# GpSimd's low half of a weight slab as one instruction of 1024 columns or as two of 512

## The chip, the cores and the metric

The kernel runs on one core of a Trainium2 chip. A core has TensorE (matmuls, PE in the profile), VectorE (DVE), ScalarE (ACT), GpSimd (POOL) and SyncE (SP, which here only issues transfers). The metric is the device time of one execution in microseconds; the lower the better. All inputs lie in the chip's main memory at the start and all outputs must be there at the end.

## The reference, cut to what matters

One trunk layer is applied to 128 context tokens and 512 latent tokens, in float32, with D = 1024 and a feed-forward width of 2816:

```python
mod = silu(cond) @ w_mod + b_mod                         # shift, scale, gate for 3 sub-layers
h = rms_norm(x, norm_pre[0]) * (1 + sc1) + sh1
x = x + 0.5 * g1 * rms_norm(swiglu(h, ffn_w_in[0], ffn_w_out[0]), norm_post[0])
h = rms_norm(x, norm_pre[1]) * (1 + sc2) + sh2
x = x + g2 * rms_norm(mixer(h, ...), norm_post[1])       # Fourier mixing and a gated linear scan
h = rms_norm(x, norm_pre[2]) * (1 + sc3) + sh3
x = x + 0.5 * g3 * rms_norm(swiglu(h, ffn_w_in[1], ffn_w_out[1]), norm_post[2])

def swiglu(h, w_in, w_out):
    g, u = split(h @ w_in, 2)
    return (silu(g) * u) @ w_out
```

The change touches the product `(silu(g) * u) @ w_out` of both feed-forwards (2816 x 1024 weights each). In the code it is called the output projection.

## The kernel before, in words

All 640 tokens are treated together, as five tiles of 128. A matmul in full float32 is replaced by three in the format fp32r. Every operand is split in two, x = hi + lo, where hi is x rounded to fp32r and lo is the rest, and TensorE adds hi·hi, hi·lo and lo·hi.

**Weights.** They come in slabs of 128 partitions x 1024 columns (512 KB). SP issues the load of a slab into a buffer (`W_in`), in the output projections as two transfers of 256 KB (line 423), once TensorE has finished the slab that held the buffer before. ScalarE makes the high half with a copy that rounds (`next_hi`, line 1203, `W_hi`). It does so when TensorE has finished an earlier slab (`after_slab`). GpSimd then makes the low half, `W_lo = W_in - W_hi` (`subtract`, line 536), in place of `W_in`. In the output projections 13 of the 88 slabs, the list `LO_DVE`, have their low half made by VectorE instead (line 1832). TensorE waits for a low half in `slab_ready`, and always for the whole slab: the semaphore `lo_done` is raised by the last instruction of a slab.

**Output projection.** The hidden values have 22 tiles of 128 features. A slab holds two feature tiles of `w_out` for 512 of the 1024 output columns, so there are 11 slabs for each half of the columns, 22 in all. They are passed twice: stage `out0A` for token tiles 0, 1 and 2 (18 matmuls of 512 columns per slab, lines 622 to 624), then `out0B` for tiles 3 and 4 (12 per slab). `out1A` and `out1B` are the same for the second feed-forward. Slab m below is the m-th of such a stage, from 0.

**The hidden values' split.** It goes on during the first eleven slabs of `out0A` and `out1A`. ScalarE rounds a hidden tile into `Mlo` (`whole_high`, line 1335; the names hi and lo are exchanged for the hidden values): tiles 2m + 6 and 2m + 7 after slab m, right behind the high half of a weight slab. VectorE subtracts (`whole_low`, line 1965): `Mhi = M - Mlo`, 128 x 640, with both inputs in SBUF. TensorE waits before slab m of this block until the tiles 0 to 2m + 1 are split:

```python
if grp == 0 and blk == 0:
    pe.wait_ge(sem(ready[0]), ready[1] + k + 2)     # k = 2 * (m % 11)
```

**Beside `out0B`** the tokens 0 to 2 of the next sub-layer are prepared: VectorE sums two norms (line 1789, one column), ScalarE takes the root, VectorE updates the residual (line 1796, 1024 columns, two SBUF inputs), ScalarE scales it (lines 1280 and 1287), TensorE transposes, VectorE and ScalarE modulate and split. VectorE's slabs of `LO_DVE` stand at fixed places in this chain, written out by hand in `first_group`.

**Order.** Each engine's program is written out by hand. No scheduler moves anything. Engines meet only in semaphores. GpSimd's loop runs over all slabs in the order of their first use, and `step` sets into how many instructions a slab's eight blocks of 128 columns are cut: 4 instructions of 256 columns in the scan heads and the first gates, else 2 of 512.

Of the kernel before, what the change touches and what calls it, by code (L numbers as in the profile page):

```python
# [12 lines left out]
FT = DFF // P  # L13
# [52 lines left out]
EARLY_GATES = 3  # L66
# [18 lines left out]
def plan():  # L85


    base, buf, free, order, need, fresh = {}, [], [], [], [], []
    held, landed = {}, {}
    for name, count, ring, again in STAGES:  # L90
        base[name] = len(buf)
        for n in range(count):
            i = len(buf)
            s = ring[n % len(ring)]
            buf.append(s)
            if again:
                free.append(None)
                order.append(order[i - count])
                need.append(None)
            else:  # L100
                free.append(held.get(s, -1))
                if name in SEVENTHS:
                    order.append(None)
                else:
                    order.append(len(fresh))
                    fresh.append(i)
                two_loads = name[:2] in ("vu", "wo") or name[:3] == "out" or (name == "merge" and MERGE[n][0] == "br")
                landed[s] = landed.get(s, 0) + (32 if two_loads else 16)
                need.append(landed[s])
            held[s] = i  # L110
    base["end"] = len(buf)


    half = FT // 2
    for f in ("0", "1"):
        free[base[f"out{f}A"] + 3] = base[f"out{f}A"] - 1
        free[base[f"out{f}B"] + 1] = base[f"out{f}A"] + half + 5
        free[base[f"out{f}B"] + 2] = base[f"out{f}A"] + half + 9
    for n, k in ((0, 11), (2, 14), (4, 17), (6, 21), (7, 21)):
        free[base["vuA"] + n] = base["out0B"] + half + k // 2  # L120
    branch = base["merge"] + MERGE.index(("br", 3))
    for n, after in ((0, branch), (1, branch), (2, branch), (6, base["woA"] - 1), (7, base["woA"] - 1)):
        free[base["woA"] + n] = after
    for n, after in ((0, base["woA"]), (1, base["woA"] + 1)) + tuple((n, base["in1A"] - 1) for n in (5, 6, 7)):
        free[base["in1A"] + n] = after
    free[base["in0s"]] = 4
    free[base["in1s"]] = base["in1A"] - 1
    return base, buf, free, order, need, fresh


def hybrid_step_kernel(nc, x_prompt, x_sample, state_hgrn, c, c_ctx, w_mod, b_mod, norm_pre, norm_post,
                       ffn_w_in, ffn_w_out, w_in, w_four, hgrn_gain, w_hgrn, w_out, lb_logits,
                       t_const, t_dft, t_mask, y_prompt, y_sample, new_state):
    BASE, BUF, FREE, ORDER, NEED, FRESH = plan()

    FIRST_LO = [(0, 0), (1, 0), (2, 0), (0, 1), (1, 1), (2, 1)]
    LO_DVE = [BASE["out0B"] + m for m in (3, 7, 10, 13, 17)]
# [76 lines left out]
    for name, count, _, _ in STAGES:  # L214
        W += [FIXED[s] if s < 6 else EXTRA if s == 11 else SEVENTH if s == 12 else KEPT[name][s - 6] for s in BUF[len(W):len(W) + count]]
# [95 lines left out]
    def sem(name):  # L311
        if name not in sems:
            sems[name] = nc.alloc_semaphore(name)
        return sems[name]
# [69 lines left out]
    def seven_slabs(f, p):  # L384
        i = BASE[SEVENTHS[f]] + 2 * p
        return i, W[i], W[i + 1]
# [145 lines left out]
    @block.gpsimd  # L532
    def _(pool):
        def subtract(i, k0, k1):
            hi, lo, full = W[i]
            return nc.gpsimd.tensor_tensor(lo[:, k0:k1, :], full[:, k0:k1, :], hi[:, k0:k1, :].bitcast(fp32),  # L536
                                           ALU.subtract)

        for i, half in FIRST_LO:
            pool.wait_ge(hi_done, i + 1)  # L540
            if half == 0 and i:
                pool.wait_ge(sem("h0_ready"), (1, KT // 2)[i - 1])
            subtract(i, 4 * half, 4 * half + 4).then_inc(sem("first_lo"), 1)
        def low(hi, lo, full):
            return nc.gpsimd.tensor_tensor(lo, full, hi.bitcast(fp32), ALU.subtract)  # L545

        def token_lows(f):
            for n, x in enumerate((T2, T1, T4)):
                pool.wait_ge(sem("t_hi"), 3 * f + n + 1)
                low(*(y[:, :, :] for y in x)).then_inc(sem("t_lo"), 1)  # L550

        def seven_low(f, p):

            _, gate, value = seven_slabs(f, p)
            s1, _, s4 = S_AT[p]
            p += f * SEVEN
            pool.wait_ge(sem("s_made"), 4 * p + 3)
            pool.wait_ge(sem("seven_hi"), 7 * p + 1)
            low(*(x[:, 0:KH, :] for x in gate)).then_inc(sem("seven_lo"), 1)
            pool.wait_ge(sem("seven_hi"), 7 * p + 4)  # L560
            low(*(x[:, :, :] for x in s1)).then_inc(sem("seven_lo"), 1)
            pool.wait_ge(sem("seven_hi"), 7 * p + 5)
            low(*(x[:, 0:KH, :] for x in value)).then_inc(sem("seven_lo"), 1)
            pool.wait_ge(sem("seven_hi"), 7 * p + 6)
            low(*(x[:, KH:KT, :] for x in value)).then_inc(sem("seven_lo"), 1)
            pool.wait_ge(sem("seven_hi"), 7 * p + 7)
            low(*(x[:, :, :] for x in s4)).then_inc(sem("seven_lo"), 1)

        for n, i in enumerate(FRESH):
            if n < 3 or i in LO_DVE:  # L570
                continue
            if i in (6, BASE["out1A"]):
                token_lows(int(i != 6))
            if i in (BASE["out0A"], BASE["out1A"]):
                for p in range(SEVEN):
                    seven_low(int(i == BASE["out1A"]), p)
            step = 2 if BASE["heads"] <= i < BASE["merge"] + 2 * EARLY_GATES else 4
            pool.wait_ge(hi_done, n + 1)
            for k in range(0, KT, step):
                m = subtract(i, k, k + step)  # L580
            m.then_inc(lo_done, 1)

    @block.tensor
    def _(pe):
# [230 lines left out]
        b11, b21, b22 = quadrant(H, 0, KH, 0, HALF), quadrant(H, KH, KT, 0, HALF), quadrant(H, KH, KT, HALF, T)  # L815
        def seven_products(f, p):
            _, gate, value = seven_slabs(f, p)
            s1, s2, s4 = S_AT[p]
            x, y, z, v = seven_banks(f, p)
# [373 lines left out]
    def _(act):  # L1193
# [230 lines left out]
        def value_highs(f, p):  # L1424

            i, _, value = seven_slabs(f, p)
            s1, s2, s4 = S_AT[p]
            p += f * SEVEN
            act.wait_ge(sem("s_made"), 4 * p + 2)
            A(s2[0][:, :, :], s2[2][:, :, :], ACT.Copy).then_inc(sem("seven_hi"), 1)  # L1430
            A(s1[0][:, :, :], s1[2][:, :, :], ACT.Copy).then_inc(sem("seven_hi"), 1)  # L1431
            act.wait_ge(sem("s_made"), 4 * p + 3)
            A(value[0][:, 0:KH, :], value[2][:, 0:KH, :], ACT.Copy).then_inc(sem("seven_hi"), 1)
            act.wait_ge(raw_full[BUF[i + 1]], NEED[i + 1])
            A(value[0][:, KH:KT, :], value[2][:, KH:KT, :], ACT.Copy).then_inc(sem("seven_hi"), 1)
            act.wait_ge(sem("s_made"), 4 * p + 4)
            A(s4[0][:, :, :], s4[2][:, :, :], ACT.Copy).then_inc(sem("seven_hi"), 1)
# [925 lines left out]
```

## Time and profile before

| | us |
|---|---|
| median of 3 runs (1403.04 to 1404.62) | 1403.21 |
| the profiled execution | 1403.82 |
| its span, first to last instruction | 1401.9 |
| TensorE busy | 1380.4 (98%) |
| GpSimd busy | 716.1 (51%) |
| VectorE busy | 722.6 (52%) |
| ScalarE busy | 578.3 (41%) |

The granted clock of TensorE was 0.999 of full speed over the span. The profile is one execution, so durations and waits read from it belong to the 1403.82 us. A row of a timeline names start, length, engine, line, instruction, tiles and count. In square brackets is the time in which the engine was idle just before and what ended it. `out0A` begins at 345.85 us, `out0B` with its own slabs at about 436 us, `out1A` at 1246.08 us.

### The profile page before, as it was taken

The numbers are of one execution on the slowest core, as the hardware profiler recorded it, in microseconds if no ns is written. First come the engines' busy times: TensorE is split into PE (matmuls) and PEld (weight loads), VectorE is DVE, ScalarE is ACT, GpSimd is POOL, SyncE is SP. The second block draws the span as 40 slices with busy tenths as digits, with TensorE's granted clock in tenths as the row PEclk, the third lists the DMA queues.
The fourth block names the chain that finished last, engine by engine and source line by source line (L and its number), as shares of the span: only waits on it lengthen the run. The fifth ranks groups of instructions, "written<-read, shape, count | busy, mean of one in ns | idle before, by whom it ended". The sixth has DMA issues, their size and how long they took to land.

```text
span 1401.9 us, 23454 instructions
## 1 busy us (share of the span) xinstructions
PE 1380.4 (98%) x9561; PEld 1261.6 (90%) x9561; DVE 722.6 (52%) x1086; ACT 578.3 (41%) x933; POOL 716.1 (51%) x528
## 2 busy tenths in 40 slices
PE   6999999999999999999999999999999999999998
PEld 5799898999888888999999999988999999988886
DVE  5726565766712431478776312235567666676033
ACT  5233333444534663244445222257243443355243
POOL 1465545465865672324223433542466655668653
PEclk9999999999999999999999999999999999999999
DMA  9756676233535651212112222333122223334465
GB/s 347 258 156 221 216 234 210 61 92 90 173 127 166 194 174 49 61 54 62 53 41 65 76 76 76 106 105 105 32 75 84 81 78 91 91 104 153 135 195 181
DMA packets 215294, 173.34 MB, mean 124 GB/s; under 512 B 6472, under 2 KB 175636, under 8 KB 215060
## 3 DMA queue, kind: packets, MB, share of 16 engines
q1 hardware_dynamic: 212448, 170.61, 39.1%
q8 instruction: 76, 1.25, 0.4%
q10 hardware_dynamic: 2740, 1.24, 0.3%
q14 instruction: 30, 0.25, 0.1%
HBM read 168.65 MB, written 3.17 MB: 123 GB/s over the span
## 4 chain that ended last, share of the span: by engine, by line
PE 91%; DVE 2%; ACT 2%; DMA 1%; issue 1%; POOL 1%; SPq 1%; ACTq 0%; DVEq 0%; POOLq 0%
PE PP L805 31%; PE PP L603 27%; PE PP L622 9%; PE PP L624 9%; PE PP L623 9%; PE PP L661 2%; DMA W_in<-in_ffn_w_in 1%; PE PP L869 1%; PE PP L995 1%; PE PP L647 1%; POOL W_lo L536 1%; PE PP L1011 1%; DVE XTOK L1796 0%; ACT W_hi L1203 0%; ACT YB L1280 0%
## 5 line engine op out<-in xcount | busy, mean ns | idle before, releaser
L536 POOL TENSOR_TENSOR W_lo<-W_in,W_hi 128x512 fp32r<-128x512 f32 (+1 forms) x308 | 386.3, 1280 | 448.2 <-ACT W_hi L1203 440.8
L545 POOL TENSOR_TENSOR W_lo<-W_in,W_hi 128x512 fp32r<-128x512 f32 x108 | 169.6, 1584 | 190.4 <-ACT S_hi L1430 186.3
L1203 ACT ACTIVATE W_hi<-W_in 128x1024 fp32r<-128x1024 f32 x145 | 153.0, 1056 | 220.6 <-PE PP L624 116.3
L622 PE MATMUL PP<-W_hi,Mlo 128*128 128x512 f32 x440 | 172.5, 392 | 2.3 <-POOL W_lo L536 1.9
L624 PE MATMUL PP<-W_hi,Mhi 128*128 128x512 f32 x440 | 171.3, 389 | 0.0
L623 PE MATMUL PP<-W_lo,Mlo 128*128 128x512 f32 x440 | 171.3, 389 | 0.0
L603 PE MATMUL PP<-Hhi,W_hi 128*128 128x320 f32 (+2 forms) x640 | 154.1, 316 | 0.0
L603 PE MATMUL PP<-Hlo,W_hi 128*128 128x320 f32 (+2 forms) x640 | 149.6, 309 | 0.0
L603 PE MATMUL PP<-Hhi,W_lo 128*128 128x320 f32 (+2 forms) x640 | 149.6, 309 | 0.0
L805 PE MATMUL PP<-Hhi,W_hi 128*128 128x320 f32 x432 | 134.9, 312 | 0.5 <-DVE TT L1989 0.5
L805 PE MATMUL PP<-Hhi,W_lo 128*128 128x320 f32 x432 | 133.5, 309 | 0.0
L805 PE MATMUL PP<-Hlo,W_hi 128*128 128x320 f32 x432 | 133.4, 309 | 0.0
L603 PEld LDWEIGHTS PP<-Hhi,W_hi 128*128 128x128 f32 x640 | 106.6, 188 | 4.7 <-issue 3.5
L545 POOL TENSOR_TENSOR S_lo<-S_in,S_hi 128x512 fp32r<-128x512 f32 x72 | 108.1, 1502 | 3.4 <-ACT S_hi L1431 3.4
L603 PEld LDWEIGHTS PP<-Hlo,W_hi 128*128 128x128 f32 x640 | 108.1, 188 | 0.0
L603 PEld LDWEIGHTS PP<-Hhi,W_lo 128*128 128x128 f32 x640 | 108.0, 188 | 0.0
L622 PEld LDWEIGHTS PP<-W_hi,Mlo 128*128 128x128 f32 x440 | 82.6, 188 | 22.0 <-issue 2.3
L624 PEld LDWEIGHTS PP<-W_hi,Mhi 128*128 128x128 f32 x440 | 82.6, 188 | 17.4
L623 PEld LDWEIGHTS PP<-W_lo,Mlo 128*128 128x128 f32 x440 | 82.6, 188 | 16.9
L805 PEld LDWEIGHTS PP<-Hhi,W_hi 128*128 128x128 f32 x432 | 81.1, 188 | 10.0 <-issue 9.1
L805 PE MATMUL PP<-T_hi,S_hi 128*128 128x320 f32 x288 | 89.0, 309 | 0.0
L805 PE MATMUL PP<-T_lo,S_hi 128*128 128x320 f32 x288 | 89.0, 309 | 0.0
(280 smaller groups left out, 2966.3 us busy)
## 6 DMA issues: line engine op xcount, KB each, us to landing
W_in<-in_ffn_w_out SPq DMA_DIRECT2D x176, 256.0 KB, 3.3
W_in<-in_ffn_w_in SPq DMA_DIRECT2D x83, 512.0 KB, 4.5
modl<-in_w_mod SPq DMA_DIRECT2D x14, 2048.0 KB, 8.1
W_in<-in_w_in SPq DMA_DIRECT2D x32, 512.0 KB, 3.8
modw<-in_w_mod SPq DMA_DIRECT2D x4, 2048.0 KB, 14.1
HL<-g_rows SPq DMA_DIRECT2D x6, 512.0 KB, 6.2
V_in<-in_w_in SPq DMA_DIRECT2D x10, 256.0 KB, 4.1
O_in<-in_w_out SPq DMA_DIRECT2D x10, 256.0 KB, 6.2
```

Of the source, the lines that this page charges most:

```text
L536: return nc.gpsimd.tensor_tensor(lo[:, k0:k1, :], full[:, k0:k1, :], hi[:, k0:k1, :].bitcast(fp32), ALU.subtract)
L545: return nc.gpsimd.tensor_tensor(lo, full, hi.bitcast(fp32), ALU.subtract)
L603: m = mm(out[:, 0:c1 - c0], w[:, k, :], src[:, c0:c1], start=lead and n == 0 and a == 0, stop=tail and n == len(x) - 1 and a == 2)
L622: mm(out, xh, wh, start=lead and kk == 0, stop=False)
L623: mm(out, xh, wl, start=False, stop=False)
L624: m = mm(out, xl, wh, start=False, stop=tail and kk == 1)
L647: return nc.tensor.transpose(out, in_, ident[0:k, 0:k])
L661: m = mm(PP[3][32 * q:32 * q + 32, 0, :], S2[:, k, 30 - 2 * i:62 - 2 * i], w[:, k, :], start=first and k < 4, stop=k >= 4, skip_group_chec ...
L805: m = mm(out, wk[:, k, :], xk[:, k, :], start=not add and k == 0 and a == 0, stop=k == KH - 1 and a == 2, skip_group_check=add)
L869: m = mm(PP[n][:, half, 0:HALF], w[:, k, :], src[:, half * HALF:(half + 1) * HALF], start=k == 0 and a == 0, stop=k == KT - 1 and a == 2)
L995: m = mm(near(pair_of(hd, lev))[32 * q:32 * q + 32, ch, :], KX[lev % 2][:, at:at + 32], queries, start=True, stop=True)
L1203: A(W[i][0], W[i][2], ACT.Copy).then_inc(hi_done, 1)
```

## The change

The low halves of the four output projection stages are cut by 8 blocks, which is one instruction of 1024 columns, in place of 4. `WHOLE_LO` lists those slabs. The slabs of `LO_DVE` are passed over before `step` is read and stay with VectorE. So 75 slabs change. The waits and the semaphore's place are the same.

```diff
     BASE, BUF, FREE, ORDER, NEED, FRESH = plan()
+
+    WHOLE_LO = [BASE[stage] + m for stage in ("out0A", "out0B", "out1A", "out1B") for m in range(FT)]
...
-            step = 2 if BASE["heads"] <= i < BASE["merge"] + 2 * EARLY_GATES else 4
+            step = 2 if BASE["heads"] <= i < BASE["merge"] + 2 * EARLY_GATES else 8 if i in WHOLE_LO else 4
             pool.wait_ge(hi_done, n + 1)
             for k in range(0, KT, step):
                 m = subtract(i, k, k + step)
             m.then_inc(lo_done, 1)
```

On GpSimd, at the turn from the last feed-forward input slab (line 545) to slabs 0 to 5 of `out0A`, there stands before (W0 to W3 are slab buffers, x2 is two instructions in a row):

```order
L545 TENSOR_TENSOR S_lo0_144<-S_in0_145,S_hi0_143 128x512
L536 TENSOR_TENSOR W1_lo_78<-W1_in_79,W1_hi_77 128x512 x2
L536 TENSOR_TENSOR W2_lo_81<-W2_in_82,W2_hi_80 128x512 x2
L536 TENSOR_TENSOR W0_lo_75<-W0_in_76,W0_hi_74 128x512 x2
L536 TENSOR_TENSOR W3_lo_84<-W3_in_85,W3_hi_83 128x4x128 x2
L536 TENSOR_TENSOR W1_lo_78<-W1_in_79,W1_hi_77 128x512 x2
L536 TENSOR_TENSOR W2_lo_81<-W2_in_82,W2_hi_80 128x512 x2
```

And at the same place after (all lines behind the new one are numbered two higher):

```order
L547 TENSOR_TENSOR S_lo0_144<-S_in0_145,S_hi0_143 128x512
L538 TENSOR_TENSOR W1_lo_78<-W1_in_79,W1_hi_77 128x1024
L538 TENSOR_TENSOR W2_lo_81<-W2_in_82,W2_hi_80 128x1024
L538 TENSOR_TENSOR W0_lo_75<-W0_in_76,W0_hi_74 128x1024
L538 TENSOR_TENSOR W3_lo_84<-W3_in_85,W3_hi_83 128x8x128
L538 TENSOR_TENSOR W1_lo_78<-W1_in_79,W1_hi_77 128x1024
L538 TENSOR_TENSOR W2_lo_81<-W2_in_82,W2_hi_80 128x1024
```

Each pair has become one instruction. Nothing has changed its place, and the other four engines' programs are the same instruction for instruction.

## Rows read from the trace of the kernel before

**Rows 1.** Page, part 1: busy us, share of the span, instructions.

```profile
PE 1380.4 (98%) x9561; PEld 1261.6 (90%) x9561; DVE 722.6 (52%) x1086; ACT 578.3 (41%) x933; POOL 716.1 (51%) x528
```

**Rows 2.** TensorE's waits: for whom, us in total, times, longest us.

```profile
PE PP L622 <- POOL W_lo L536: 1.9, 3, 0.7
...
PE PP L622 <- DVE W_lo L1832: 0.3, 1, 0.3
```

**Rows 3.** Timeline of TensorE, five slab starts in the output projections.

```profile
345.85 0.47 PE L622 MATMUL PP<-W_hi,Mlo 128*128 128x512 f32 x1 [0.66 <-POOL W_lo L536]
...
378.94 0.50 PE L622 MATMUL PP<-W_hi,Mlo 128*128 128x512 f32 x1
...
447.86 0.50 PE L622 MATMUL PP<-W_hi,Mlo 128*128 128x512 f32 x1 [0.63 <-POOL W_lo L536]
...
465.68 0.50 PE L622 MATMUL PP<-W_hi,Mlo 128*128 128x512 f32 x1 [0.30 <-DVE W_lo L1832]
...
483.16 0.50 PE L622 MATMUL PP<-W_hi,Mlo 128*128 128x512 f32 x1
```

**Rows 4.** Timelines of GpSimd and VectorE at 256, 512 and 1280 columns.

```profile
546.05 0.74 POOL L536 TENSOR_TENSOR W_lo<-W_in,W_hi 128x256 fp32r<-128x256 f32 x1 [26.93 <-ACT W_hi L1203]
...
392.65 2.54 POOL L536 TENSOR_TENSOR W_lo<-W_in,W_hi 128x512 fp32r<-128x512 f32 x2 [1.54 <-ACT W_hi L1203]
...
1012.76 2.96 POOL L545 TENSOR_TENSOR T_lo<-T_in,T_hi 128x1280 fp32r<-128x1280 f32 x1
...
1013.06 3.21 DVE L1919 TENSOR_TENSOR S_in<-W_in 128x512 f32<-128x512 f32 x1 [0.45 <-DMA W_in<-in_ffn_w_in]
```

**Rows 5.** Timelines of VectorE and GpSimd during the first eleven slabs of `out0A`.

```profile
340.88 1.55 DVE L1965 TENSOR_TENSOR Mhi<-M,Mlo 128x640 fp32r<-128x640 f32 x2
...
351.37 20.31 POOL L536 TENSOR_TENSOR W_lo<-W_in,W_hi 128x512 fp32r<-128x512 f32 x12 [1.44 <-ACT W_hi L1203]
...
375.65 10.56 DVE L1965 TENSOR_TENSOR Mhi<-M,Mlo 128x640 fp32r<-128x640 f32 x6 [3.28 <-ACT Mlo L1335]
...
376.96 1.92 DVE L1965 TENSOR_TENSOR Mhi<-M,Mlo 128x640 fp32r<-128x640 f32 x1
...
378.17 1.87 POOL L536 TENSOR_TENSOR W_lo<-W_in,W_hi 128x512 fp32r<-128x512 f32 x1
```

**Rows 6.** Timelines of ScalarE and of SP's queue, slabs 5, 6, 8 and 9 of `out0A`.

```profile
358.57 1.06 ACT L1203 ACTIVATE W_hi<-W_in 128x1024 fp32r<-128x1024 f32 x1 [1.79 <-PE PP L624]
...
362.65 1.06 ACT L1203 ACTIVATE W_hi<-W_in 128x1024 fp32r<-128x1024 f32 x1 [1.77 <-PE PP L624]
...
367.83 1.25 SPq L423 DMA_DIRECT2D W_in<-in_ffn_w_out  x1
...
373.93 1.06 ACT L1203 ACTIVATE W_hi<-W_in 128x1024 fp32r<-128x1024 f32 x1 [4.37 <-DMA W_in<-in_ffn_w_out]
374.89 1.35 ACT L1335 ACTIVATE Mlo<-M 128x640 fp32r<-128x640 f32 x2
376.15 1.04 ACT L1203 ACTIVATE W_hi<-W_in 128x1024 fp32r<-128x1024 f32 x1
```

**Rows 7.** Timelines of GpSimd and VectorE in `out0B`.

```profile
459.17 2.64 POOL L536 TENSOR_TENSOR W_lo<-W_in,W_hi 128x512 fp32r<-128x512 f32 x2 [0.95 <-ACT W_hi L1203]
...
459.31 1.25 DVE L1789 TENSOR_TENSOR ST<-ST 128x1 f32<-128x1 f32 x1
...
461.03 1.86 DVE L1796 SCALAR_TENSOR_TENSOR XTOK<-YB,ST,XTOK 128x1024 f32<-128x1024 f32 x1
...
476.98 6.13 POOL L536 TENSOR_TENSOR W_lo<-W_in,W_hi 128x512 fp32r<-128x512 f32 x4 [0.95 <-ACT W_hi L1203]
```

**Rows 8.** Timelines of SP's queue, ScalarE and TensorE, slab 8 of `out1A`.

```profile
1266.93 1.34 SPq L423 DMA_DIRECT2D W_in<-in_ffn_w_out  x1
...
1273.19 1.06 ACT L1203 ACTIVATE W_hi<-W_in 128x1024 fp32r<-128x1024 f32 x1 [2.39 <-DMA W_in<-in_ffn_w_out]
...
1278.98 0.39 PE L622 MATMUL PP<-W_hi,Mlo 128*128 128x512 f32 x1
```

## The prediction

> **What bounds the kernel now.** I read the page's first part first. TensorE is busy for 98% of the span and GpSimd for 51% [rows 1]. So saved GpSimd time is worth nothing by itself. It counts only where TensorE stands still for a low half. The second view is who TensorE waited for. In the stages at hand that is 1.9 us for GpSimd, three times, and 0.3 us once for VectorE [rows 2]. The third is TensorE's timeline at the starts where it paused in these stages [rows 3]. The row at 345.85 (and its twin 400 us later in the second feed-forward) shows 0.66 us of idle time after GpSimd, and the one at 447.86 shows 0.63. A matmul there normally follows the last one by 0.23 us. By that measure, counting the slow restart behind each gap, the two stages' pauses come to about 3.9 us: 0.73, 0.11, 0.28, 0.90, 0.57 and 0.25 in the first feed-forward, 0.73, 0.11 and 0.17 in the second. This is an addition over single matmuls of the trace. It is the most that any faster low half can give back.
>
> The reader should then look at 378.94 in that group. No releaser is named, but a VectorE instruction from 376.96 lasts 1.92 us and ends at 378.88 [rows 5]. It makes Mhi, the second half of the hidden values' split (line 1965), and TensorE needs Mhi of hidden tiles 0 to 2m+1 before slab m of this first block. So VectorE is already last to arrive there, with no margin at all.
>
> **What the changed operation costs.** The sizes beside it are in the trace: 256 columns take 0.74 us, a back-to-back pair of 512 takes 2.54 (1.29 and 1.25), and 1280 columns take 2.96 [rows 4]. The slope is 2.15 ns per column between the first two and 2.17 between the last two. A straight line gives 2.40 us for 1024 columns. The bounds are 2.35 and 2.54 (no saving at all), and I take 2.40. With 75 slabs changed (88 less the 13 of LO_DVE) GpSimd is busy 75 x 0.14 = 10 us less, beside a TensorE that waits for it 1.9 us.
>
> **What it costs VectorE.** Two Mhi instructions in a row without GpSimd beside them take 1.55 us, 0.82 the first. With GpSimd at work one takes 1.92, and a 512-column GpSimd instruction then takes 1.87 in place of 1.29 [rows 5]. The two engines alternate: 1.24 us of GpSimd, then about 0.6 of VectorE, a pitch of 1.83 us. Six of these follow each other from 375.65 for 10.56 us [rows 5]. The last row of [rows 4] shows that the length of the GpSimd instruction decides: a VectorE instruction of 512 columns that begins 0.3 us after a 1280-column one takes 3.21 us and ends 0.55 us behind it. A 1024-column instruction therefore gives a pitch of 2.36 + 0.6 = 2.96 us for *one* Mhi, where 3.67 us held *two*. GpSimd gets faster under contention, VectorE slower by 1.13 us per instruction.
>
> The Trainium skill states this as a rule, and it speaks against the change: on the page "SBUF — State Buffer", section "Who interferes with whom", the read port shared by GpSimd and a VectorE instruction with two SBUF inputs is an exclusive lock, held for the whole instruction. By that rule merging two instructions removes VectorE's only opening between them and the sum comes out positive. If the port were shared in small portions instead, the sum would be only the savings below, about -0.7 us. The rows agree with the lock.
>
> **Output projection of the first feed-forward, tokens 0 to 2.** TensorE takes 4.08 us per slab (high halves start 4.08 apart, at 358.57 and 362.65, each released by the end of a slab [rows 6]), and the slab behind starts about 0.26 before such a row. So slab 4 began near 362.4, and slab 8 would have begun near 378.7.
> The start: the first low half ends at 345.57 instead of 345.70, slab 1's at 349.12 instead of 349.93. That gives back 0.13 + 0.11 = 0.24 us.
> Slabs 2 to 5: GpSimd starts slab 2 at 351.37 [rows 5], ends at 353.77, slab 3 at 356.73, slab 4 at 359.69. The high half of slab 5 is done at 359.63 [rows 6], so GpSimd queues for the port while VectorE holds it until 360.3, and ends at 362.65. VectorE's Mhi 6, 7, 8 and 9 each follow one of these: 354.4, 357.4, 360.4, 363.3. TensorE wants Mhi 9 for slab 4 at 362.4 - 0.24 = 362.2, so it stands 1.1 us.
> Slabs 8 and 9: the high half of slab 8 starts at 373.93, released by its transfer, which SP issued at 367.83 behind the loads of gains and mask [rows 6]. TensorE leaves slab 4, whose buffer it takes, at 367.5 even with the wait above, so these times stay. GpSimd: 375.07 to 377.47. Mhi 16 (its input ready at 375.6 [rows 6]) ends at 378.15. Slab 9's high half was done at 377.19 [rows 6], so GpSimd is in the queue and holds the port from 378.07 to 380.43. Mhi 17 ends at 381.1. TensorE starts slab 8 at 381.2 instead of 378.94 [rows 3]. The first wait is contained in this, since both ends are fixed by the transfer. Afterwards slab 9 finds Mhi 19 made at 384.8 and begins at 385.4, so no third wait. **Term: +2.2 us.** Bounds: 0 if VectorE passes twice in a row, 3.2 if the transfer is late by the first wait too.
>
> **The same, tokens 3 and 4.** TensorE takes 2.72 us per slab (12 matmuls in place of 18). At 447.86 it waited for a low half whose first part had itself been blocked. One instruction ends 0.1 sooner, and the VectorE slab before it another 0.1: -0.2. At 465.68 it waited for a low half by VectorE. The chain before it: a one-column VectorE sum (line 1789) from 459.31 takes 1.25 us, blocked by the first part of GpSimd's pair from 459.17. Then the residual update (line 1796) from 461.03 takes 1.86, blocked by the second part [rows 7]. With one instruction the sum waits until 461.7 and the update then runs free from 462.2 to 463.45, where it ended at 462.89 before: +0.57. At 483.16 it waited for GpSimd, whose four parts from 476.98 end at 483.11 [rows 7]. By the same chain the update runs from 480.0 to 481.2 and blocks the next slab's one instruction, which ends at 483.56: +0.45. **Term: +0.8 us** (bounds -0.3 and +1.5). The update's delays otherwise fall into TensorE's work.
>
> **The second feed-forward.** Tokens 0 to 2 have the same order and nearly the same times. Slab 4 waits 1.07 us by the same count. Slab 8's transfer is issued at 1266.93, right after slab 4 left its buffer (no mask load here), and ends at 1273.19 [rows 8]. If it stays, Mhi 17 ends at 1280.4 and TensorE, which started slab 8 at 1278.98, loses 1.5. If it moves by the whole 0.9 us, it loses 2.5. It is slower than usual because the gains' load drains beside it, which speaks for staying. I take **+1.9**. Tokens 3 and 4: VectorE's chain there has 0.3 us or more to spare each time, GpSimd gains 0.13 per slab: **0** (bounds -0.2 and +0.6).
>
> **Sum.** 2.2 + 0.8 + 1.9 = +4.9 us. The profiled execution took 1403.82 us (span 1401.9), so 1408.7. The median of the runs is 1403.21, and 4.9 on top gives 1408.1. The transfers of the other stages, the matmuls and the final chain (which hangs on ScalarE and VectorE, with no GpSimd) stay as they are.
>
> **Rivals.**
> *It comes out even.* VectorE gets two Mhi through before GpSimd queues. The point that decides: slab 5's high half must be done later than VectorE's release at 360.2 (it is done at 359.6), and slab 9's later than 378.1 (it is done at 377.2). For it: the margins are only 0.6 and 0.9 us. Against it: they would have to fall in both feed-forwards, and where both wait, the trace alternates strictly. Then only the savings stand: -0.24 twice, -0.2: 1402.5. If it happens in one feed-forward alone, 1406.
> *It comes out faster by more than the measurement's grain.* GpSimd's earlier low halves would have to erase nearly all of the 3.9 us of pauses: 1399.3 at the very best. Against it: only 1.9 us of them are GpSimd's.
> *The waits feed each other.* Every TensorE delay delays the buffers, so the transfer of slab 8, and the update chain of tokens 3 and 4 runs into one more long instruction (each costs up to 1.13 us). For it: loads are issued right after a slab's end. Upper bounds added: 3.2 + 1.5 + 2.5 + 0.6 = 7.8: 1411.0.
>
> **How the numbers follow.** Forecast, slower by 3.5 to 6 us: 0.65. Waits feeding each other: 0.12. Even, wholly or nearly: 0.20 (a part of it, where one feed-forward escapes, still ends slower: 0.05). Faster by over 0.2%: 0.03. What can be told from no change is 0.2% here, 2.8 us. So slower 0.82, same 0.15, faster 0.03. The range 1403.8 to 1411.0 leaves out most of the even case and the far tail. The likeliest case's own range is 1406.7 to 1409.2.
>
> **What would show it.** In the changed profile: 75 GpSimd instructions of 1024 columns at 2.4 us alone and near 3.0 in contention, VectorE's Mhi at about 3.0 us instead of 1.9, with TensorE newly waiting for line 1965's successor at slabs 4 and 8 of both feed-forwards. TensorE's wait for GpSimd falls below 1.9 us, its waits for VectorE grow by some 4 to 5. I am wrong if Mhi keeps its 1.9 us, if 1024 columns cost other than 2.35 to 2.54, or if the slab 8 start does not move.

## The result and the profile after

The changed kernel took 1407.42 us (median of 12 runs, 1406.36 to 1409.0), the kernel before 1404.44 us in the same sessions (12 runs). The ratio is 1.0019 with a 95% interval of 1.0011 to 1.0028, so it is slower by 2.7 us, with an interval of 1.5 to 3.9. The forecast was slower by 4.9 us with a range of 0.6 to 7.8. The direction and most of the places were right. The size was not: 4.9 is 1.8 times the measured 2.7 and lies outside its interval.

The first part of the changed kernel's page and its waits of TensorE answer [rows 1, 2]. The columns are those of before.

```profile
PE 1379.8 (98%) x9561; PEld 1260.9 (90%) x9561; DVE 725.5 (52%) x1086; ACT 578.7 (41%) x933; POOL 691.6 (49%) x453
```

```profile
PE PP L624 <- DVE Mhi L1967: 3.1, 3, 1.3
PE PP L624 <- POOL W_lo L538: 1.6, 4, 0.5
...
PE PP L624 <- DVE W_lo L1834: 0.8, 1, 0.8
```

GpSimd has lost 24.5 us of busy time (716.1 to 691.6) and the kernel is slower. TensorE's idle time for GpSimd went from 1.9 to 1.6 us, that for VectorE's Mhi (line 1967 is 1965 of before) from none to 3.1 in three waits, that for the low half of a slab made by VectorE from 0.3 to 0.8.

The new operation itself, in groups by shape on GpSimd and at two places without contention in the timeline, answers [rows 4]:

```profile
L538 POOL TENSOR_TENSOR W_lo<-W_in,W_hi 128x1024 fp32r<-128x1024 f32 x75 | 186.0, 2487 | 131.0 <-ACT W_hi L1205 130.8
```

```profile
399.46 2.40 POOL L538 TENSOR_TENSOR W_lo<-W_in,W_hi 128x1024 fp32r<-128x1024 f32 x1 [1.68 <-ACT W_hi L1205]
403.54 2.40 POOL L538 TENSOR_TENSOR W_lo<-W_in,W_hi 128x1024 fp32r<-128x1024 f32 x1 [1.69 <-ACT W_hi L1205]
```

Alone it takes 2.40 us, the value read off the straight line. The mean of all 75 is 2.49, with the contention. Then the split of the hidden values in `out0A`. The two Mhi before slab 4, the one before slab 8, and GpSimd's slab 9 beside it answer [rows 5]; TensorE's starts answer [rows 3]:

```profile
357.79 5.95 DVE L1967 TENSOR_TENSOR Mhi<-M,Mlo 128x640 fp32r<-128x640 f32 x2
...
378.61 3.00 DVE L1967 TENSOR_TENSOR Mhi<-M,Mlo 128x640 fp32r<-128x640 f32 x1
...
377.96 2.97 POOL L538 TENSOR_TENSOR W_lo<-W_in,W_hi 128x1024 fp32r<-128x1024 f32 x1
```

```profile
346.29 0.47 PE L624 MATMUL PP<-W_hi,Mlo 128*128 128x512 f32 x1 [0.52 <-POOL W_lo L538]
...
363.80 0.50 PE L624 MATMUL PP<-W_hi,Mlo 128*128 128x512 f32 x1 [0.91 <-DVE Mhi L1967]
...
381.67 0.50 PE L624 MATMUL PP<-W_hi,Mlo 128*128 128x512 f32 x1 [1.26 <-DVE Mhi L1967]
...
450.12 0.50 PE L624 MATMUL PP<-W_hi,Mlo 128*128 128x512 f32 x1 [0.15 <-POOL W_lo L538]
...
468.48 0.50 PE L624 MATMUL PP<-W_hi,Mlo 128*128 128x512 f32 x1 [0.83 <-DVE W_lo L1834]
...
486.35 0.50 PE L624 MATMUL PP<-W_hi,Mlo 128*128 128x512 f32 x1 [0.36 <-POOL W_lo L538]
...
1266.93 0.50 PE L624 MATMUL PP<-W_hi,Mlo 128*128 128x512 f32 x1 [0.89 <-DVE Mhi L1967]
```

The reader should see one Mhi per 3 us where both engines have work, in place of one per 1.8, TensorE's new waits at slab 4 of both stages and at slab 8 of the first only. Against [rows 3] the starts lie 0.44, 2.73, 2.26, 2.80 and 3.18 us later (slab 0, slab 8, and slabs 4, 10 and 16 of `out0B`). The start of `out1A`, at 1249.41 against 1246.08, lies 3.33 later. The first 0.44 is made of 0.57 that had come before any changed instruction, less 0.13 given back there. The start of `out0A` varied by up to 1.4 us between the profiles below (345.64 to 347.08), nearly all of it before any changed instruction, so I count from the start of each stage.

### The profile page after: what moved, and what is told of

It reads as the page before. It is cut to its first block, busy times and chain, and to the rows that moved or that the text cites. A ratio compares the mean times of both kernels' runs of the same rounds, so it can differ in the third digit from the quotient of the medians.

```text
span 1406.0 us, 23379 instructions
## 1 busy us (share of the span) xinstructions
PE 1379.8 (98%) x9561; PEld 1260.9 (90%) x9561; DVE 725.5 (52%) x1086; ACT 578.7 (41%) x933; POOL 691.6 (49%) x453
## 4 chain that ended last, share of the span: by engine, by line
PE 88%; DVE 5%; ACT 3%; DMA 2%; issue 1%; POOL 1%; SPq 1%; ACTq 0%; DVEq 0%; POOLq 0%
PE PP L807 31%; PE PP L605 27%; PE PP L624 8%; PE PP L625 7%; PE PP L626 7%; PE PP L663 2%; DVE Mhi L1967 2%; DMA W_in<-in_ffn_w_in 1%; PE PP L871 1%; PE PP L997 1%; POOL W_lo L538 1%; ACT W_hi L1205 1%; PE PP L649 1%; DMA W_in<-in_ffn_w_out 1%; PE PP L1013 1%
## 5 line engine op out<-in xcount | busy, mean ns | idle before, releaser
L538 POOL TENSOR_TENSOR W_lo<-W_in,W_hi 128x256 fp32r<-128x256 f32 (+2 forms) x233 | 361.8, 1573 | 476.9 <-ACT W_hi L1205 469.6
```

## The experiments

Pauses are counted over single matmuls, as in the prediction: what a slab's first two matmuls follow later than the usual 0.23 us. Times over or under the kernel before are worked out from the ratio, whose runs share a chip and a session.

**One part alone: tiles 0 to 2.** 

```diff
-    WHOLE_LO = [... for stage in ("out0A", "out0B", "out1A", "out1B") for m in range(FT)]
+    WHOLE_LO = [... for stage in ("out0A", "out1A") for m in range(FT)]
```

> One instruction of 1024 columns only in the stages for token tiles 0 to 2 (out0A and out1A); tiles 3 and 4 keep two of 512. Theory (VectorE's Mhi subtractions are shut out for a whole GpSimd instruction): Mhi takes 3.0 us in contention, TensorE pauses about 1 us at slab 4 of both stages and 1.3 us at slab 8 of the first, less 0.25 us saved at each start: +2.2 us in out0A, +0.9 in out1A (up to +2.4 if its slab 8 pauses too), so 3.1 us over the kernel before. Rival (the cost lies in tiles 3 and 4, where VectorE's residual update is shut out): no more than 0.5 us over.

Measured: 1406.95 us, ratio 1.0023 (1.0011 to 1.0034), 3.2 us over. The pauses for Mhi are 1.16 and 1.26 at slab 4 and slab 8 of `out0A` and 1.17 at slab 4 of `out1A`. Slab 8 of `out1A` has none again. By the clock the whole of the loss is in this part (3.1 were expected). The pauses put 0.4 us more into the other part, which the clock cannot tell.

**The other part alone: tiles 3 and 4.**

```diff
+    WHOLE_LO = [... for stage in ("out0B", "out1B") for m in range(FT)]
```

> One instruction of 1024 columns only in the stages for token tiles 3 and 4 (out0B and out1B). Theory: the start of slab 4 comes 0.45 us earlier, the starts after it 0.55 and 0.4 us later, together +0.4 to +0.5 us in out0B and 0 in out1B: 0.4 us over the kernel before, not to be told from it. Rival (most of the loss is here): 2.5 us or more over.

Measured: 1403.79 us, ratio 0.9996 (0.9987 to 1.0004), 0.6 us under with an interval of 1.8 under to 0.6 over. In the trace `out0B` gives back 0.32 at slab 4 and loses 0.54 at slab 10 and 0.39 at slab 16. The waits of TensorE:

```profile
PE PP L624 <- POOL W_lo L538: 2.0, 4, 0.7
...
PE PP L624 <- DVE W_lo L1834: 0.8, 1, 0.8
```

The places are as expected. By the pauses it is +0.6 us together (0.4 to 0.5 expected), too small for the clock. `out1B` gains about 0.2.

**The port, without shortening GpSimd's instruction.** Mhi of the hidden tiles from 4 on is computed from another first input, which lies in PSUM. This version leaves out the real Mhi, so its outputs are not the layer's, and only its times count:

```diff
         def whole_low(f, j):
             dve.wait_ge(sem("whole_hi"), f * FT + j + 1)
+            if j >= EARLY_PAIRS:
+                V.tensor_tensor(two(Mhi[:, j, :]), halves(1), two(Mlo[:, j, :].bitcast(fp32)), ALU.subtract)\
+                    .then_inc(sem("mid_split"), 1)
+                return
```

> The changed kernel, with the Mhi subtraction of hidden tiles 4 to 21 taking its first input from PSUM in place of SBUF, so that it has one SBUF input (the computed Mhi values are others). GpSimd's instructions are those of the changed kernel. Theory (only an instruction with two SBUF inputs is shut out): Mhi takes 0.8 to 0.9 us, the pauses at slabs 4 and 8 are gone, GpSimd's 1024 columns take 2.40 us throughout, and of the change's 4 us some 3 to 3.5 go: 0 to 1 us over the kernel before. Rival (the long instruction is not the cause, but the late slab transfer at slab 8, or TensorE's waits for the low halves themselves): the pauses stay at 1.0 and 1.3 us, and the time at 3 us over.

Measured: 1402.97 us, ratio 0.9991 (0.9982 to 1.0). In its timelines VectorE and GpSimd during slabs 3 to 5:

```profile
356.63 0.81 DVE L1968 TENSOR_TENSOR Mhi<-PP,Mlo 128x640 fp32r<-128x640 f32 x1
359.99 0.82 DVE L1968 TENSOR_TENSOR Mhi<-PP,Mlo 128x640 fp32r<-128x640 f32 x1 [2.55 <-ACT Mlo L1337]
```

```profile
353.60 4.78 POOL L538 TENSOR_TENSOR W_lo<-W_in,W_hi 128x1024 fp32r<-128x1024 f32 x2
359.41 2.41 POOL L538 TENSOR_TENSOR W_lo<-W_in,W_hi 128x1024 fp32r<-128x1024 f32 x1 [1.04 <-ACT W_hi L1205]
```

An Mhi with one input from SBUF takes 0.8 us in the middle of a 1024-column instruction of 2.4 us. Neither delays the other here. All pauses at slabs 4 and 8 are gone although every long instruction is still there. The Trainium skill says the same on "SBUF — State Buffer", section "Who interferes with whom": a VectorE instruction with at most one SBUF input, outside VectorE's 2-port modes, keeps to its own pair of ports and does not contend with GpSimd. The 0.81 and 0.82 us agree. So the loss in these stages is the exclusion of VectorE work with two SBUF inputs, and not the long instruction by itself, and not a late transfer alone (slab 8's high half comes as late here, at 28.3 us of `out0A` and 27.1 of `out1A`). I expected 0 to 1 us over. It came 1.3 under, with an interval that ends at 0. Its pauses are 0.6 us less than those of the kernel before, the savings at the starts of `out0A` and `out1A` among them. The rest is within the interval and not explained.

**The late transfer at slab 8.** The changed kernel with the loads of gains and mask later in SP's program:

```diff
-                if grp == 0 and m == (4 if b == 1 else 8):
+                if grp == 0 and m == (4 if b == 1 else 11):
                     load_gains(b)
```

> The changed kernel, with the loads of gains and mask placed three slabs later in SP's program of both output projections (before slab 11 in place of slab 8). Theory (the pause at slab 8 needs the weight transfer held up by these loads, which makes ScalarE's high halves of slabs 8 and 9 come close together): slab 8 finds its transfer landed, its high half starts at TensorE's pace, and the 1.3 us pause at slab 8 of out0A goes, the 1 us pauses at slab 4 stay: 1.3 us under the changed kernel, about 1.7 to 2.5 over the kernel before. Rival (the pause at slab 8 comes from VectorE falling behind all the way): it stays over 1 us and the time does not move from the changed kernel's.

Measured: 1405.42 us, ratio 1.0009 (1.0 to 1.0017), 1.3 us over, and so 1.4 less than the change itself cost (1.3 expected). The two waits at slab 4 are left, that at slab 8 is gone:

```profile
PE PP L624 <- DVE Mhi L1967: 1.8, 2, 0.9
PE PP L624 <- POOL W_lo L538: 1.6, 4, 0.5
```

So the pause at slab 8 needs both: a transfer that lands late and brings two slabs close together, and long instructions that keep VectorE out while it catches up.

**The same move on the kernel before.** 

> The kernel before with the loads of gains and mask placed before slab 11 in place of slab 8, GpSimd's instructions as before. Theory: the transfer of slab 8 lands at its usual time in both stages, so its high half starts at TensorE's pace and the 0.28 us pause at slab 8 of out0A goes: 0.3 us under the kernel before, which the clock cannot tell. It also tells what the changed kernel's slab 8 loses by the transfer alone. Rival: the pause stays, since the split of the hidden values is late by itself.

Measured: 1404.63 us, ratio 1.0 (0.9988 to 1.0011). The 0.28 us pause at 378.94 [rows 3] is gone from the trace. The clock cannot tell it.

**Why the second feed-forward lost nothing at slab 8.** The prediction had 1.5 to 2.5 us there. In the kernel before, slab 8's transfer was issued 20.85 us after the stage's first matmul, and its high half started at 27.11 [rows 8]. Slab 9's followed 2.23 us behind, as soon as ScalarE was free:

```profile
1275.42 1.05 ACT L1203 ACTIVATE W_hi<-W_in 128x1024 fp32r<-128x1024 f32 x1
```

In the changed kernel (stage start 1249.41) the pause at slab 4 moved the issue to 21.94, and the high halves started at 26.03 and 4.08 us behind:

```profile
1275.44 1.06 ACT L1205 ACTIVATE W_hi<-W_in 128x1024 fp32r<-128x1024 f32 x1 [1.76 <-PE PP L626]
...
1279.52 1.06 ACT L1205 ACTIVATE W_hi<-W_in 128x1024 fp32r<-128x1024 f32 x1 [1.76 <-PE PP L626]
```

Both were released by TensorE. The two parts of slab 8's transfer landed 3.0 and 3.5 us after their issue, the second at 25.83, where in the kernel before they took 4.3 and 4.8 us and the second landed at 27.03. So the later issue landed first, and TensorE, which now releases slab 9's high half, came later. To test this I took away the pause at slab 4 that had moved the issue:

```diff
+    WHOLE_LO = [BASE[stage] + m for stage in ("out0A", "out1A") for m in range(FT) if m < 2 or m > 5]
+    WHOLE_LO += [BASE[stage] + m for stage in ("out0B", "out1B") for m in range(FT)]
```

> The changed kernel with slabs 2 to 5 of out0A and out1A back in two instructions of 512. Theory (in out1A the changed kernel lost nothing at slab 8 because the pause at slab 4 let slab 8's transfer be issued about 1 us later, behind the gains' load and not among it, and so it landed earlier): the pauses at slab 4 go, slab 8's transfer in out1A is issued near 20.8 us of the stage in place of 21.9 and lands near 27 in place of 26 or sooner, and a pause of 1.5 to 2 us appears at slab 8 of out1A; in out0A the pause at slab 8 grows from 1.3 to about 2.2. Time 0 to 1 us over the changed kernel, 3 to 4.5 over the one before, although fewer instructions are long. Rival (landing times scatter by chance): no pause at slab 8 of out1A, 1.5 to 2.5 us over the kernel before.

Measured: 1408.26 us, ratio 1.0030 (1.0020 to 1.0040), 4.2 over. Its timelines of SP, ScalarE and TensorE at slab 8 of `out1A` (stage start 1249.15) answer [rows 8]:

```profile
1266.89 1.07 SPq L445 DMA_DIRECT2D HL<-g_rows  x2
1269.94 0.82 SPq L426 DMA_DIRECT2D W_in<-in_ffn_w_out  x2
```

```profile
1276.06 1.06 ACT L1206 ACTIVATE W_hi<-W_in 128x1024 fp32r<-128x1024 f32 x1 [3.79 <-DMA W_in<-in_ffn_w_out]
```

```profile
1283.27 0.50 PE L625 MATMUL PP<-W_hi,Mlo 128*128 128x512 f32 x1 [1.12 <-DVE Mhi L1968]
```

Issued at 20.8, its high half at 26.9, slab 9's high half 2.23 us behind, and the pause appeared: 1.39 us with its restart, a little under the 1.5 to 2 expected. In `out0A` the two pauses became one of 2.58 (2.2 expected), and slab 8 started 35.31 us after the stage's first matmul, in the changed kernel 35.38. So without the first wait the second ends at the same time. With eight slabs fewer in long instructions the kernel is no faster than the changed one.

The profiles of the runs with real Mhi in which the gains' load stands before slab 8 and slabs 8 and 9 are long show when the pause comes (the kernel before stands beside them), in us from the stage's first matmul (`out1A`; the last line is `out0A` of the changed kernel):

| kernel | gains issued | slab 8 issued | its high half | slab 9's | apart | Mhi pause at slab 8 |
|---|---|---|---|---|---|---|
| before | 17.80 | 20.85 | 27.11 | 29.34 | 2.23 | (halves of 512) |
| slab4_free | 17.74 | 20.79 | 26.91 | 29.14 | 2.23 | 1.39 |
| changed | 17.69 | 21.94 | 26.03 | 30.11 | 4.08 | none |
| a_only | 17.69 | 21.95 | 26.36 | 30.12 | 3.76 | none |
| chain_quarters | 17.66 | 21.91 | 26.84 | 30.07 | 3.23 | none |
| changed, out0A | 17.68 | 21.91 | 28.18 | 30.40 | 2.22 | 1.53 |

Slab 8's high half starts 8.3 to 9.3 us after the issue of the gains' load in the five lines of `out1A`, although the transfer itself was issued 3.1 or 4.3 us after it. The start in the changed kernel is TensorE's, the four others wait for the transfer. In `b_only`, where these slabs are in halves and the issues lie as in the kernel before, it was 10.0, so the time is not fixed.

VectorE passes twice in a row where the high halves are far enough apart for one long instruction and one Mhi, about 2.4 + 0.6 = 3.0 us, and is shut out between them where they are closer. The 3.0 is an estimate. The profiles have pauses at 2.2 to 2.4 us apart and none at 3.2 or more, and nothing between.

The pause at slab 8 of `out0A` varies with the transfer, too. It is 1.53 us in the changed kernel, 1.26 in `a_only` and 1.02 in `chain_quarters`, whose instructions in this stage are the same.

**Shorter instructions.** The kernel before with slabs 2 to 10 in four of 256:

```diff
+    WHOLE_LO = [BASE[stage] + m for stage in ("out0A", "out1A") for m in range(2, FT // 2)]
-            ... else 4
+            ... else 2 if i in WHOLE_LO else 4
```

> The kernel before, with slabs 2 to 10 of out0A and out1A in four GpSimd instructions of 256 columns in place of two of 512 (all other slabs in two of 512). Theory (one Mhi passes per GpSimd instruction): in contention the pitch falls to 0.69 + 0.6 = 1.3 us, Mhi takes 1.3 to 1.4 us where it took 1.9, the 0.28 us pause at slab 8 of out0A goes unless the low half itself is now last there, no pause at slab 4; time 0 to 0.4 us under the kernel before. Rival (the instruction count or total GpSimd time decides, not the length): Mhi takes 1.9 us or more and TensorE waits at slab 4 or 8 more than before.

Measured: 1408.81 us, ratio 1.0031 (1.0019 to 1.0044), 4.4 over. This expectation failed. Its timelines of VectorE, GpSimd and TensorE at slabs 2 and 3:

```profile
353.47 2.56 DVE L1967 TENSOR_TENSOR Mhi<-M,Mlo 128x640 fp32r<-128x640 f32 x2 [2.42 <-ACT Mlo L1337]
...
356.90 2.39 DVE L1967 TENSOR_TENSOR Mhi<-M,Mlo 128x640 fp32r<-128x640 f32 x2 [0.87 <-ACT Mlo L1337]
```

```profile
351.94 6.66 POOL L538 TENSOR_TENSOR W_lo<-W_in,W_hi 128x256 fp32r<-128x256 f32 x7 [2.31 <-ACT W_hi L1205]
```

```profile
355.50 0.47 PE L624 MATMUL PP<-W_hi,Mlo 128*128 128x512 f32 x1 [0.65 <-POOL W_lo L538]
```

Mhi takes 1.3 us, as expected. But GpSimd now gives way up to four times per slab and pays 0.3 us more for its four starts (alone, four of 256 take 2.81 us and two of 512 take 2.54), and TensorE waits for *its* low halves: 0.89 and 0.45 at slabs 2 and 3, 0.87 and 0.44 at 8 and 9 of `out0A`, 0.89 and 0.44 at slabs 2 and 3 of `out1A`. All its pauses together are 3.0 us more than those of the kernel before. I had looked at VectorE's margins and not at GpSimd's. In [rows 5] both engines are last by turns, and two parts are the balance.

**Shorter instructions for two slabs in tiles 3 and 4.** The changed kernel, with

```diff
+    QUARTER_LO = [BASE["out0B"] + m for m in (9, 15)]
-            ... else 8 if i in WHOLE_LO else 4
+            ... else 2 if i in QUARTER_LO else 8 if i in WHOLE_LO else 4
```

> The changed kernel, with slabs 9 and 15 of out0B (those that meet VectorE's norm sum and residual update) in four instructions of 256 columns, all other changed slabs in one of 1024. Theory (in tiles 3 and 4 the loss comes from the one-column sum and the update being shut out by that one slab): the sum takes under 0.8 us where it took 2.3, the pauses at slab 10 (0.95 us with its restart) and slab 16 (0.47) of out0B go nearly, 1.2 us under the changed kernel; slabs 4 and 8 of out0A stay as they are. Rival (these pauses come with the whole stage's timing, for instance from ScalarE or the transfers): they stay within 0.2 us.

Measured: 1407.35 us, ratio 1.0014 (1.0005 to 1.0023). The chain of the changed kernel and then of this one:

```profile
461.59 2.35 DVE L1791 TENSOR_TENSOR ST<-ST 128x1 f32<-128x1 f32 x1
...
464.40 1.28 DVE L1798 SCALAR_TENSOR_TENSOR XTOK<-YB,ST,XTOK 128x1024 f32<-128x1024 f32 x1
```

```profile
461.70 0.70 DVE L1792 TENSOR_TENSOR ST<-ST 128x1 f32<-128x1 f32 x1
...
462.88 1.29 DVE L1799 SCALAR_TENSOR_TENSOR XTOK<-YB,ST,XTOK 128x1024 f32<-128x1024 f32 x1
```

```profile
465.51 0.50 PE L625 MATMUL PP<-W_hi,Mlo 128*128 128x512 f32 x1 [0.47 <-POOL W_lo L539]
```

The sum of two columns of one element takes 2.35 us behind the long instruction and 0.70 behind the short one, and the update starts 1.6 us earlier after it. The pauses of the changed kernel at slabs 10 and 16 (1.11 and 0.63) are gone, but in their place slabs 9 and 15 wait 0.73 each for their own low halves, which the update has stopped. Of 1.2 us expected, 0.3 came by these pauses. The clock has the kernel 2.0 us over the one before (0.7 to 3.2) and cannot tell it from the changed one. The mechanism was right. I had not asked what is late next.

**A version by the theory, twice.** Long instructions in slabs 0, 1 and 11 to 21 of the A stages, where TensorE waits for GpSimd or no Mhi is made, and in the B stages. Halves in slabs 2 to 10 of the A stages, where Mhi is made. Gains and mask later. First with slabs 9 and 15 of `out0B` in four parts, then with these in two:

```diff
+    WHOLE_LO = [BASE[stage] + m for stage in ("out0A", "out1A") for m in range(FT) if m < 2 or m >= FT // 2]
+    WHOLE_LO += [BASE[stage] + m for stage in ("out0B", "out1B") for m in range(FT)]
+    WHOLE_LO = [i for i in WHOLE_LO if i - BASE["out0B"] not in (9, 15)]      # second version
-                if grp == 0 and m == (4 if b == 1 else 8):
+                if grp == 0 and m == (4 if b == 1 else 11):
```

> A version by the theory: 1024 columns where TensorE waits for GpSimd or VectorE has no two-input work (slabs 0, 1 and 11 to 21 of out0A and out1A, all of out0B and out1B but two), two of 512 in slabs 2 to 10 of the A stages, four of 256 in slabs 9 and 15 of out0B, and the loads of gains and mask before slab 11. Theory: 0.24 us less at each A stage's start, 0.28 at slab 8 of out0A, 0.3 to 0.45 at slab 4 of out0B, 0.5 at its slab 10, 0.2 at its slab 16: 1.6 to 2 us under the kernel before, at the edge of what can be told. Rival (long instructions cost wherever they stand): at or over the time before.

> As the version 'placed' (long instructions only in slabs 0, 1 and 11 to 21 of the A stages and in the B stages, gains and mask loaded before slab 11), but slabs 9 and 15 of out0B in two of 512 as in the kernel before, in place of four of 256. Theory (a low half there waits for VectorE's residual update however it is cut, and two parts are the best balance): the pauses at slabs 9 and 15 (0.73 us each with their restarts) give way to those of the kernel before at 10 and 16 (0.57 and 0.25): 0.6 us under 'placed', 1.2 us under the kernel before by the pauses. Rival (four parts are better): more pauses than 'placed'.

Measured: 1403.62 us, ratio 0.9986 (0.9977 to 0.9995), and 1402.72 us (1402.25 to 1403.39, 12 runs), ratio 0.9985 (0.9977 to 0.9993) against 1404.17. Both beat both kernels, the second by 2.1 us over the kernel before (interval 1.0 to 3.2). Its waits of TensorE:

```profile
PE PP L626 <- POOL W_lo L540: 1.5, 3, 0.5
...
PE PP L626 <- DVE W_lo L1836: 0.3, 1, 0.3
```

By the pauses of the two feed-forwards' stages it should be 1.2 us under the kernel before (3.1 against 4.3 us, the slow restarts behind transposes counted in both), and the four-part version 0.6. The clock's intervals hold 1.2 for the one and just not 0.6 for the other. The difference between the two versions goes the way expected in the trace and cannot be told by the clock. The first version's 1.6 to 2 us came by the clock (2.0, interval 0.7 to 3.2) but not in its pauses, which gave 0.6. So that number was met by luck: pauses of 0.73 us at slabs 9 and 15 stood where I had expected savings. Both versions also contain the later load, whose part is not measured by itself. On the kernel before it came to nothing by the clock (between 1.7 us under and 1.5 over).

## Why the prediction was right, and where not

- *The price of 1024 columns* (2.40 us): right.
- *Alternation.* 2.96 us per pair of instructions predicted, 2.97 and 2.98 seen. Mhi at 3.0 us: right. With one input in PSUM instead of SBUF it is gone, so this is shown.
- *The start of each A stage*, -0.24: seen as 0.13 at slab 0 and 0.11 at slab 1: right.
- *Slab 4 of `out0A`*: 1.1 us predicted, 1.18 with the restart seen. *Slab 8*: +2.2 net predicted against [rows 3], and 2.73 - 0.57 = 2.16 seen. Right, and the part of the transfer is shown by moving it. That it was met to 0.04 us is luck, since the pause varied by 0.5 us between profiles with the same instructions there.
- *`out0B`*, +0.8: -0.2, +0.57 and +0.45 predicted; -0.47, +0.54 and +0.38 seen, +0.45 together. Right in its places, its first term undersized.
- *`out1A`*, +1.9: **wrong**. Seen +0.9, all of it at slab 4. The step that failed is "If it stays, Mhi 17 ends at 1280.4 ... If it moves by the whole 0.9 us, it loses 2.5". I moved the transfer with TensorE's pause or left it, and kept slab 9's high half 2.2 us behind slab 8's in both cases. But slab 9's high half is released by TensorE, which the pause at slab 4 had made 0.9 us later, while the transfer hung on the gains' load, which had gone out before that pause. So the two moved apart, past the 3.0 us. Had the high half of slab 8 stayed at 27.11, slab 9's at 30.11 would have been just 3.0 behind. That it came earlier than before is in no term of the prediction, and why the transfer did so is open. The even case of my own rivals names this very condition for slab 9, and I gave it a chance without following it through the pause at slab 4. The kernel without that pause got the pause at slab 8 back.
- *`out1B`*, 0: about -0.2.
- The twin of the first pause lies 900 us later (345.85 and 1246.08), not 400 as the prediction has it. Nothing is worked out from it.
- *The sum.* 2.16 + 0.45 + 0.94 - 0.2 = 3.3 us by the trace in place of 4.9. The profile's span grew by 4.1. Of it 0.6 lies before the first changed instruction and differs between any two profiles, and 0.3 in the unchanged stages between `out0B` and `out1A`. Of the 1.6 us predicted too much, 1.0 is `out1A`. The clock says 2.7 (1.5 to 3.9).
- *The rivals.* "It comes out even" needed slab 5's high half later than VectorE's release, and it did not come so late. "The waits feed each other" is the opposite of what happened: the first wait took away the second in `out1A`. In `out0A` the wait at slab 8 ended at the time that the transfer set, with or without the first wait (35.38 and 35.31), as predicted.
- The busy time of GpSimd fell by 24.5 us where I had reckoned 10. The rest is mostly time in which VectorE had shut it out, counted as busy: in the kernel before a 512-column instruction takes 1.87 in place of 1.29 [rows 5]. I infer this from the means and did not test it by itself.

## What to carry to other kernels

Where two engines exclude each other for whole instructions, the length of an instruction is a priority. Merging two gives the merging engine the port and takes an opening from the other, and splitting does the reverse. Before changing a length, look up the margins of *both* at every place where a third engine waits for one of them, and choose the length per place: here long ones in 55 slabs, two parts in 18 and in the two that meet the residual update, together with the later load gave 2.1 us by the clock (1.2 by the pauses), and one length for all 75 cost 2.7. A pause of TensorE also moves whatever TensorE releases, but not what hangs on an earlier transfer, so two steps that stood close together can part, or meet.

## What the runs showed that I had not expected

- A VectorE subtraction with one input in PSUM and one in SBUF runs in 0.82 us for 640 columns beside GpSimd's subtraction, the same as with both in SBUF and GpSimd idle [rows 5].
- A two-input VectorE instruction of one column took 2.35 us behind a GpSimd instruction of 1024. With the port free, just before slab 4 of `out0B`, the same instruction takes 0.14.
- A slab transfer behind the gains' load (1 MB in two issues) landed 8.1 to 9.9 us after the gains' issue in `out1A`, whether it was issued 3.1 or 4.3 us after it. In the three profiles with the later issue it landed at 25.8 to 26.8 us of the stage, in the four with the earlier one and the same pace before it (the kernel before, `slab4_free`, `psum_in` and `b_only`) at 26.8 to 27.7. Each of the later issues landed before each of the earlier ones. Why is open.
